# RMS norms by residual times a diagonal of roots on TensorE, and the second block's parameters prepared inside the last feed-forward

## The diff under test

Nothing moves between the DMA queues. On the engines:

- **Turn.** For r = 0 to 4 DVE writes, per token tile, the identity times the tile's root, 128x128 (`root_diagonal`, into `diagonals`), and TensorE multiplies each 128x128 tile of the residual by it (`mm(o, h_tile, diag)`), in place of scaled tokens and a transpose. The result, scaled and feature-major, is the same. r = 5 to 7 keep scaling and transposes.
- **Order on DVE after a feed-forward** (r = 2, 4). The last of the four residual additions no longer stands behind the first root's two steps, and both roots' steps come ahead of both diagonals.
- **Second-block parameters.** The four `prow2` transposes move into the last feed-forward, behind its last gemm of 256 columns, into the free bank `ring[3]`; ACT's copies, exponential and `in_col` move ahead of its four square sums; POOL's lambda sums wait for the first product of the last feed-forward; lambda itself is finished ahead of the root of r = 4.
- **Residual of the second block, layer 0.** Taken from `h` times root times gain, then times ALPHA; POOL's memset of the shift row is dropped.

DVE at r = 2 (the border between the two layers of the first stack) before: additions to the residual, variance steps (`norm_small`), scaling of tile 0 (L1749) and of tile 1 (L1759).

The diff, cut to its core:

```diff
-            def turned(r, with_params=False):
+            def turned(r, with_params=False, centred=False):
                 def turn(t, k):
                     o = acc[k // 2][:, (k % 2) * SEQ + t * P:(k % 2) * SEQ + (t + 1) * P]
-                    return nc.tensor.transpose(o, n_tok[:, t, k * P:(k + 1) * P], ident)
+                    if centred:
+                        return nc.tensor.transpose(o, n_tok[:, t, k * P:(k + 1) * P], ident)
+                    return mm(o, h[:, t, k * P:(k + 1) * P], diag[:, t, :], start=True, stop=True)
...
                             gemm(c + 1, x, None, y, [wide_bank(v + 1, 0)], 8, 256, nh, nl)
+                            if l == DEPTH - 1:
+                                pe.wait_ge(rows2_loaded, 16 * N_SECOND_ROW_DMAS)
+                                for q in range(2 * DEPTH):
+                                    last = nc.tensor.transpose(wide_bank(v + 1, 1)[:, q * P:(q + 1) * P], prow2[:, q, :], ident)
+                                last.then_inc(pt_ready, 1)
...
-                keep_clock(10, ring[3])
+                keep_clock(10, ring[1])
...
-            pool.memset(scale_rows[:, 1, :], 0.0).then_inc(zero_ready, 1)
             roots(2 * DEPTH - 1)
             pool.wait_ge(lam_loaded, 16 * 4)
+            pool.wait_ge(prod_ready, FF_PAIRS * (DEPTH - 1) + 1)
...
+            def second_params():
+                act.wait_ge(pt_ready, 3)
+                act.wait_ge(zero_ready, 3)
+                for l in range(1, DEPTH):
+                    off = 2 * (l - 1) * P + P2["ln2_g"]
+                    chain(A(in_cols[:, l, :, :].rearrange("p a b -> p (a b)"), ring[3][:, off:off + 16], ACT.Copy))
+                chain(A(in_cols[:, 0, 0, :], ring[3][:, 109:117], ACT.Copy))
+                for l in range(DEPTH):
+                    off = 2 * l * P
+                    chain(A(pall2[:, l, 0:32], ring[3][:, off:off + 32], ACT.Copy, scale=0.5))
+                    chain(A(pall2[:, l, 32:109], ring[3][:, off + 32:off + 109], ACT.Copy))
+                    chain(A(pall2[:, l, 109:233], ring[3][:, off + P:off + P + 124], ACT.Copy, scale=0.5))
+                act.wait_ge(lam_done, 1)
+                chain.restart()
+                A(small[:, 0:2 * DEPTH], small[:, 8:8 + 2 * DEPTH], ACT.Exp).then_inc(lam_exp, 1)
...
+                if l == DEPTH - 1:
+                    second_params()
+                    load_in_col(0)
                 for q in range(4):
                     act.wait_ge(h_added, l * 4 + q + 1)
                     square_sum(q // 2, q % 2)
...
+            def root_diagonal(r, t):
+                dve.wait_ge(root_ready, r * 2 + t + 1)
+                ts(diag[:, t, :], ident, norm_small[:, 3, t:t + 1], None, MUL).then_inc(n_scaled if t else n_first, 3 if t else 2)
+
+            def both_diagonals(r, first, half_summed, summed, second_root_first=False):
+                second = root(r, 1, False)
+                for _ in first:
+                    pass
+                dve.wait_ge(ss_ready, half_summed)
+                next(second)
+                if not second_root_first:
+                    root_diagonal(r, 0)
+                dve.wait_ge(ss_ready, summed)
+                for _ in second:
+                    pass
+                if second_root_first:
+                    root_diagonal(r, 0)
+                root_diagonal(r, 1)
...
-            dve.wait_ge(root_ready, 1)
-            for half_ in range(2):
-                ts(unit(n_tok, 0, half_), unit(h, 0, half_), norm_small[:, 3, 0:1], None, MUL).then_inc(n_first, 1)
-            dve.wait_ge(root_ready, 2)
-            for lo, hi in ((0, 256), (256, 512), (512, 1024)):
-                ts(n_tok[:, 1, lo:hi], h[:, 1, lo:hi], norm_small[:, 3, 1:2], None, MUL).then_inc(n_scaled, 1)
+            dve.wait_ge(ident_loaded, 16)
+            for t in range(TOK):
+                root_diagonal(0, t)
...
-                second_tokens(l * 2 + 1, first, False, l * 8 + 5, l * 8 + 6)
+                both_diagonals(l * 2 + 1, first, l * 8 + 5, l * 8 + 6)
...
-                second_tokens(l * 2 + 2, first, False, l * 8 + 9, l * 8 + 10)
+                both_diagonals(l * 2 + 2, first, l * 8 + 9, l * 8 + 10, True)
...
+                    if l == 0:
+                        n = chain(stt(out=x, in0=x, scalar=norm_small[:, 3, t:t + 1], in1=scale_rows[:, 0, cols], op0=MUL, op1=MUL))
+                        chain.sync(n)
+                        chain(ts(x, x, ALPHA, None, MUL))
```

More of the change, by code:

```diff
@@ L960, in _ @@
                 down_last(C1 - 1, cx, 0, l * FF_PAIRS + FF_PAIRS)
-                keep_clock(10, ring[3])
-            pe.wait_ge(rows2_loaded, 16 * N_SECOND_ROW_DMAS)
-            for i in range(2 * DEPTH):
-                last = nc.tensor.transpose(ring[2][:, i * P:(i + 1) * P], prow2[:, i, :], ident)
-            last.then_inc(pt_ready, 1)
+                keep_clock(10, ring[1])
             for l in range(DEPTH):
@@ L1737, in steps, with second_tokens @@
                     next(first, None)
-            def second_tokens(r, first, centred, half_summed=None, summed=None):
-                second = root(r, 1, centred)
+            def root_diagonal(r, t):
[3 more added lines that the diff above has]
+                second = root(r, 1, False)
                 for _ in first:
                     pass
-                if not centred:
-                    dve.wait_ge(ss_ready, half_summed)
-                    next(second)
-                    dve.wait_ge(root_ready, r * 2 + 1)
-                    for half_ in range(2):
-                        ts(unit(n_tok, 0, half_), unit(h, 0, half_), norm_small[:, 3, 0:1], None, MUL).then_inc(n_first, 1)
-                    dve.wait_ge(ss_ready, summed)
+                dve.wait_ge(ss_ready, half_summed)
[8 more added lines that the diff above has]
+                root_diagonal(r, 1)
+            def second_tokens(r, first):
+                second = root(r, 1, True)
+                for _ in first:
+                    pass
                 for _ in second:
@@ L2071, in _ @@
                     else:
-                        first = root(l * 2 + 2, 0, False)
-                        dve.wait_ge(ss_ready, l * 8 + 8)
-                        steps(first, 2)
                         multiplied(C1 - 1, cx)
@@ L2077, in _ @@
                     tt(x, x, acc[2 * half_ + t][:, :], ADD).then_inc(h_added, 1)
+                first = root(l * 2 + 2, 0, False)
+                dve.wait_ge(ss_ready, l * 8 + 8)
+                steps(first, 2)
                 dve.sem_inc(ring_free, U1 - U1_FFN - 2 * FF_PAIRS)
-                second_tokens(l * 2 + 2, first, False, l * 8 + 9, l * 8 + 10)
+                both_diagonals(l * 2 + 2, first, l * 8 + 9, l * 8 + 10, True)
                 chain.restart()
-            dve.wait_ge(zero_ready, 5)
+            dve.wait_ge(zero_ready, 4)
             for l in range(DEPTH):
```

44 lines of the change are left out of this document (13 added, 31 removed).

## The program it belongs to

```python
def rms_norm(x, w):
    y = xf * lax.rsqrt(jnp.mean(xf * xf, axis=-1, keepdims=True) + RMS_EPS)
    return (y * w.astype(jnp.float32)).astype(x.dtype)

# first_block, for l in range(2):
    n = rms_norm(h, norm1_w[l]);  proj = einsum('bld,de->ble', n, w_in[l])   # then SSD and short convolution
    h = h + einsum('ble,ed->bld', mix, w_out[l])
    n = rms_norm(h, norm2_w[l]);  h = h + conv_ffn(n, ...)
  return rms_norm(h, final_norm_w)
# second_block, for l in range(2):
    lam = exp(sum(lq1 * lk1)) - exp(sum(lq2 * lk2)) + lambda_init
    x = layer_norm(ALPHA * x + m @ w_o[l], ln1_g[l], ln1_b[l])
    x = layer_norm(ALPHA * x + h @ w_ff2[l] + b_ff2[l], ln2_g[l], ln2_b[l])
```

## The kernel as it stood

| | us |
|---|---|
| median of 3 runs (1682.93 to 1683.48) | 1683.14 |
| profiled execution, time | 1682.33 |
| profiled execution, span from first to last instruction | 1680.5 |
| PE busy / DVE busy / ACT busy / POOL busy | 1662.5 / 1331.1 / 980.9 / 64.4 |
| mean granted clock of TensorE | 0.998 |

### Profiler output for the unedited kernel

The page is one execution under the profiler, slowest core; times in us unless marked ns, Lnnn a source line. Parts: engine busy times, 40 slices in busy tenths (PEclk is TensorE's granted clock), DMA queues, the critical chain, the costliest instruction groups (busy, mean ns, idle before and its releaser), DMA issues.

```text
span 1680.5 us, 27054 instructions
## 1 busy us (share of the span) xinstructions
PE 1662.5 (99%) x10683; PEld 1481.4 (88%) x10690; DVE 1331.1 (79%) x2077; ACT 980.9 (58%) x1631; POOL 64.4 (4%) x79
## 2 busy tenths in 40 slices
PE   9999999999999999999999999999999999999998
PEld 7999888888999988888899889888879988978886
DVE  7877678888877758888899998766679999786666
ACT  5567556565757656666644875545454487555444
POOL 2000000000200000000000011000000000100000
PEclk9999999999999999999999999999999999999999
DMA  7665555555556646555466454656547645466553
GB/s 241 187 190 176 180 172 195 183 199 163 176 176 190 189 161 203 190 197 190 162 203 200 151 188 154 212 188 196 180 148 225 203 150 176 156 208 200 187 190 100
DMA packets 237788, 308.11 MB, mean 183 GB/s; under 512 B 6531, under 2 KB 198749, under 8 KB 237661
## 3 DMA queue, kind: packets, MB, share of 16 engines
q1 hardware_dynamic: 237353, 306.26, 56.7%
q10 hardware_dynamic: 308, 0.12, 0.0%
HBM read 301.04 MB, written 1.11 MB: 180 GB/s over the span
## 4 chain that ended last, share of the span: by engine, by line
PE 88%; DVE 8%; ACT 2%; issue 1%; POOL 0%; POOLq 0%; DVEq 0%; ACTq 0%
PE ring_banks L542 65%; PE bank L542 17%; DVE weights_lo L1671 3%; DVE conv_sums L2110 1%; PE bank L872 1%; PE bank L981 1%; PE bank L992 1%; PE ring_banks L784 1%; ACT weights_hi L1231 1%; PE bank L880 0%; PE bank L832 0%; PE bank L1017 0%; ACT decay L1317 0%; PE bank L797 0%; DVE pair L2241 0%
## 5 line engine op out<-in xcount | busy, mean ns | idle before, releaser
L1671 DVE TENSOR_TENSOR weights_lo<-raw_weights,weights_hi 128x1024 fp32r<-128x1024 f32 (+1 forms) x550 | 643.5, 1211 | 98.4 <-ACT weights_hi L1231 97.2
L542 PE MATMUL ring_banks<-input_parts,weights_hi 128*128 128x256 f32 (+1 forms) x4000 | 691.6, 325 | 5.3 <-DVE weights_lo L1671 2.0
L1231 ACT ACTIVATE weights_hi<-raw_weights 128x1024 fp32r<-128x1024 f32 (+1 forms) x552 | 544.2, 1036 | 194.3 <-PE bank L542 94.9
L542 PEld LDWEIGHTS ring_banks<-input_parts,weights_hi 128*128 128x128 f32 x4000 | 592.8, 190 | 67.8 <-issue 9.9
L542 PE MATMUL ring_banks<-input_parts,weights_lo 128*128 128x256 f32 x2752 | 373.7, 283 | 0.0
L542 PEld LDWEIGHTS ring_banks<-input_parts,weights_lo 128*128 128x128 f32 x2752 | 356.7, 191 | 7.3
L542 PE MATMUL bank<-weights_hi,hidden_hi 128*128 128x512 f32 x432 | 111.3, 392 | 0.0
L542 PE MATMUL bank<-weights_hi,hidden_lo 128*128 128x512 f32 x432 | 110.0, 389 | 0.0
L542 PE MATMUL bank<-weights_lo,hidden_hi 128*128 128x512 f32 x432 | 109.9, 389 | 0.0
L2110 DVE SCALAR_TENSOR_TENSOR conv_sums<-conv_padded,params_second_layer,conv_sums 128x256 f32<-128x256 f32 x240 | 99.2, 480 | 0.0
L542 PEld LDWEIGHTS bank<-weights_hi,hidden_lo 128*128 128x128 f32 x432 | 81.1, 188 | 16.9
(11 more groups left out here) (267 smaller groups left out, 1703.8 us busy)
## 6 DMA issues: line engine op xcount, KB each, us to landing
raw_weights<-in_w_in SPq DMA_DIRECT2D x103, 1024.0 KB, 5.3
raw_weights<-in_w_ff SPq DMA_DIRECT2D x64, 1024.0 KB, 5.5
raw_weights<-in_w_ffn_up SPq DMA_DIRECT2D x44, 1024.0 KB, 5.1
raw_weights<-in_w_ffn_down SPq DMA_DIRECT2D x22, 1024.0 KB, 4.9
raw_weights<-in_w_out SPq DMA_DIRECT2D x16, 1024.0 KB, 5.2
squares<-decay_rows SPq DMA_DIRECT2D x16, 512.0 KB, 4.7
raw_weights<-in_w_o SPq DMA_DIRECT2D x8, 1024.0 KB, 5.1
pair<-pair SPq DMA_DIRECT2D x64, 64.0 KB, 2.9
```

Of the source, the lines that this page charges most:

```text
L542: return mm(o, w, x, start=first, stop=last, skip_group_check=True)
L1231: A(whi[:, t, i * n:(i + 1) * n], raw[:, s, i * n:(i + 1) * n], ACT.Copy).then_inc(hi_done, 1)
L1671: tt(wlo[:, t, r], raw[:, s, r], whi[:, t, r].bitcast(f32), SUB).then_inc(w_ready, 1)
```

## On the chip

Change in run time: +0.28%.

| | before | after |
|---|---|---|
| median, us (8 runs each, on one chip) | 1683.26 (1682.65 to 1683.78) | 1687.90 (1687.53 to 1688.73) |
| ratio after / before, 95% interval | | 1.0028 [1.0018, 1.0038] |
| profiled execution, time | 1682.33 | 1687.77 |
| profiled execution, span | 1680.5 | 1685.9 |
| mean granted clock of TensorE | 0.998 | 0.999 |

The change costs 4.64 us, 0.28% with an interval from 0.18 to 0.38%. The page of the changed kernel, its busy times and the chain that ended last, answers to the earlier trace rows: TensorE has 8.6 us more, DVE 8.3 us less, and the span grows by 5.4 us.

The account below looks back on a forecast made before the run. TensorE, busy 1662.5 of 1680.5 us, was taken to bound the kernel. Terms of 4.43 us, less restarts of 0.1 at each of r = 1 to 3, gave +4.1 on 1683.14: 1687.2 us, range 1685.4 to 1688.8.

Parts of the forecast that it names:

- A product is two records, 0.22 us: In the turns: each product takes 0.22 us against 0.109 per transpose, adding 8.8 us over 80 products before idle time returns.
- r = 0, +0.88: First norm: eight products delay parameter rows, DVE's copies and the first gemm by 0.88 us.
- r = 1, +1.25: Norm r = 1: same start, an unbroken 3.52 us turn instead of 2.27 us, so 1.25 us more.
- r = 2, +1.10: Norm r = 2: turn starts at 415.72 instead of 415.55, gemm at 419.24 instead of 418.14, 1.10 us more.
- r = 3, +0.42: Norm r = 3: a 3.52 us turn replaces TensorE's 3.11 us stand, 0.42 us more, lambda products moved or not.
- The 0.3 us taken off for restarts: First gemms at r = 1 to 3: TensorE's restarts vanish with inputs further ahead, saving 0.1 us each.
- r = 4 and the parameter rows, +0.34 and +0.44: Norm r = 4: DVE, held by products, delays the gemm 0.34 us; four parameter transposes cost 0.44 in the last feed-forward.
- What was costed at nothing: Lambda products in the feed-forward, ACT's ten small instructions before r = 4, DVE's savings and other later places: 0 us.
- Rival 2: In the turns: a product costs one record, sum -3.1 us, 1680.0; most of it within the 0.22 for no change.
- rival 3: In the turns: a product costs four transposes, 0.44 us; sum +20 us, 1703; chance 0.01.
- Rival 4: At r = 2 and 4: POOL's second root holds the first diagonal, products 0.5 us later each; 1688.2, chance 0.11.
- The sum: Whole kernel: norm and parameter terms total 4.43 us, +4.1 after restarts, giving 1687.2 us; chance 0.62.

Follow-up runs that it names:

- x3_plain_ff: Changed kernel with plain transposes of the residual instead of products at r = 1 and 3, root scaling left out there: 1685.47 against 1683.01 us before.
- x2_norms: Kernel before plus only the products, diagonals, DVE's order and the residual; parameters and lambda unchanged: 1687.47 against 1683.01 us.
- x1_params: Kernel before plus only the parameter and lambda part of the change; scaling and transposes kept: 1681.92 against 1683.01 us.
- x4_rows_first: Changed kernel with r = 0's two parameter-row transposes ahead of tile 0's products instead of behind them: 1687.66 against 1683.01 us before.
- x5_border: Kernel before with later lambda sums, earlier in_col, two fewer clock matmuls (r = 4), DVE reordered (r = 2, 4): 1681.73 against 1683.18 us.
- x11_more_128: Changed kernel with 128 more DVE memsets of 4 columns behind the diagonals of r = 4: 1690.89 against 1682.98 us before.
- x7_five_more: Changed kernel with five more DVE memsets of 8 columns behind the diagonals of r = 4: 1687.66 against 1683.18 us before.
- x9_more_64: Changed kernel with 64 more DVE memsets of 8 columns behind the diagonals of r = 4: 1687.37 against 1683.02 us before.
- x10_more_32: Changed kernel with 32 more DVE memsets behind the diagonals of r = 4: 1687.27 against 1683.02 us before.

## Review

### Why the prediction was right, point by point

- **A product is two records, 0.22 us.** Right. A turn is 32 records in one stretch, 0.112 us from start to start, so 0.223 us for a product against 0.109 for a transpose, and x3_plain_ff gives 1.22 us back at each norm by taking one of two away. Rival 2 (0.11 us) and rival 3 (0.44 us) are out; TensorE's busy time rose by 8.6 us of the 8.8 that 80 products should add. The Trainium skill ("TensorE: Matmul & The Clock Gate", Terms) says that transpose mode is 4x faster for float32. The records here show a factor of 2.
- **r = 0, +0.88.** Right: 4.25 against 3.37 from turn to gemm (4.17 against 3.29 in x2_norms and x1_params). The copies came at 11.32 and the gemm at 13.30 instead of the 10.9 and 13.0 named; 0.31 of that is the later first turn of this execution. The row names ACT's input parts as the gemm's last wait, and they hang on the same copies (ACT stands 1.69 us for them); DVE's split ends at 13.04, 0.26 us ahead of the gemm, as before (11.85, 12.11). x4_rows_first shows that the copies do wait behind the products.
- **r = 1, +1.25; r = 2, +1.10; r = 3, +0.42.** Measured by stages 1.25, 1.07 and 0.37. Each turn is unbroken, the diagonals take 0.28 to 0.30 us, and at r = 2 the turn starts 0.13 late behind the first diagonal (0.17 forecast).
- **The 0.3 us taken off for restarts** in the first gemms was the step that was mis-sized: of the stands behind a gemm's first record one vanished at r = 1 (1.2 us into the gemm, 0.19 us from start to start before, 0.12 after) and one at r = 2 (0.17 before), 0.12 us in all, and r = 3 had none to lose. The three stages together came out 0.08 under their terms.
- **r = 4 and the parameter rows, +0.34 and +0.44.** Measured 0.94 for both. The transposes cost 0.41 in the feed-forward; the border cost 0.53 rather than 0.34. The turn began where it was put, but DVE's first step came 2.61 us behind its start (825.23 to 827.84) instead of the 2.40 worked out: the first record behind a stand was followed after 0.18 us, the others at 0.112 instead of 0.109, and DVE started 0.42 behind the start of the last of them instead of 0.31. ACT was released by DVE and DVE by TensorE, as named.
- **What was costed at nothing.** Lambda's sums in the feed-forward: between 645 and 818 us TensorE has no gap over 0.02 us, although POOL's five instructions took 3.87 us there instead of the 1.78 that they take in x2_norms. That nothing would have changed had they stayed at r = 3 came out so (218.00 against 218.02), but not because a diagonal is short: x2_norms held it for 0.67 us, under the cover of tile 0's products. ACT's ten small instructions: covered, with 0.70 us left. DVE's shorter residual: nothing, and nothing gained. But the stages of attention, which I had at nothing, cost 0.62 us. Of these 0.50 went with the place of two instructions in DVE's program, for which the prediction had no term; the other 0.12 is as small as the scatter between traces. That DVE's program is 5 instructions shorter is the change's doing; that stands then fell on the scores is chance.
- **Rival 4** (POOL's second root goes ahead of the first diagonal and holds it): out. At r = 2 the diagonal begins 0.08 us ahead of the root and takes its 0.29 us; it is POOL's root that takes 0.61 instead of 0.55; at r = 4 it is ahead by 0.04 us, and neither is longer. In x2_norms a diagonal that began behind POOL's product was held; that a root would hold it too was not run, and it was missed by 0.08 and 0.04 us.
- **The sum.** 4.1 forecast, 4.64 by medians, 1687.9 against 1687.2. The terms proper gave 4.51 (forecast 4.43 without the restarts), attention 0.62. That the sum came within 0.5 us is luck in part: some 0.2 us too much was taken off for restarts, the 0.62 of attention was missing, and the medians differ by 0.5 us less than the stages add up to. That 0.5 would be the start, the one part that the stages leave out: over the traces here the first turn of kernels with transposes begins at 8.74 to 9.98, with products at 9.05 to 9.92, and the profile of before had the earliest of all. How much of it is the kernel's was not settled, since the runs behind the medians were not traced.

### What to carry to other kernels

A product with a diagonal does the work of scaling and transposing at once, but on the engine that bounds the kernel: 16 x 0.11 us of a second record against the 0.5 to 1.4 us that TensorE stood inside a turn at r = 1 to 3 (2.27 to 3.11 long, 1.75 of it transposes) is a loss, however much DVE is freed. Count such a trade on the bounding engine's list first, and look for what the freed engine's order is worth without it; here x5_border gave 1.45 us without a single product, 0.86 of it by the place of POOL's sums and 0.4 by two clock matmuls. And compare traces by stages between fixed landmarks: differences of 0.2 us stand out there, when medians scatter by 1 us.

### What the runs showed of the hardware that I had not expected

DVE can stand for 0.2 to 0.36 us at a single instruction for a reason that lies in the instruction's place in its program. The changed kernel shows it at the numbers 1343 and 1983 of DVE's stream, x11_more_128 at 1215 and, at the same two operations as the changed kernel, at 1471 and 2111; all of these lie 63 beyond a multiple of 128. With 5, 32 or 64 instructions more ahead of them both operations start without the stand, with 128 they have it again. In the three kernels without it no other two neighbouring instructions of DVE, from the first inputs of r = 4 to the end, start over 0.06 us closer or farther apart than in the changed kernel. So a handful of instructions more or fewer, far away, can cost or give 0.25 us at a short chain on the critical path.

That there is such a place at every 128th instruction is not shown. In x7_five_more, x9_more_64 and x10_more_32 some two dozen other instructions of the second block have such numbers, and none of them stands; number 1983 of x7_five_more, for one, starts 0.20 us behind one of 0.29 us, just as the same instruction does in the other kernels. What else it takes is open. The Trainium skill ("Runtime: NRT & Kernel Launch", Instruction fetch mechanics) says that instructions are refilled in blocks of 256 and that crossing a block is mostly hidden. Whether refilling is behind these stands no run here shows, and 1343 and 1983 lie two and a half such blocks apart.

Where DVE and POOL overlap, the one that comes second can be held. In x2_norms the diagonal that started 0.14 us behind a POOL instruction ended with it, 0.67 us instead of 0.29. In the last feed-forward of the changed kernel two of POOL's sums, begun behind DVE's weight splits, took 1.13 and 1.06 us; the same two took 0.22 and 0.20 in x2_norms. Not every overlap costs a full wait: at r = 2 of the changed kernel POOL's root, 0.08 us behind a diagonal, took 0.61 instead of 0.55, and at r = 4, 0.04 us behind, the usual 0.55. The Trainium skill ("SBUF — State Buffer", SBUF: two separate sides) says that whichever of the two starts first gets their shared port pair for the whole instruction and the other fully blocks. The diagonal of x2_norms and the two sums agree with it, the two roots do not show it.
